# When a bias table is loaded, where three weight splits stand, and a sync loop written out, in a DiT-style MoE layer on one core

**Profiler page.** One profiled execution on the slowest core, in us unless ns is written; L12 is line 12 of the kernel. 1 busy time (PEld: TensorE's weight loads), 2 busy tenths in 40 slices (PEclk: granted clock), 3 DMA queues, 4 the chain that ended last, 5 costly groups with the idle time before them and its releaser, 6 DMA issues.

```text
span 1222.0 us, 24025 instructions
## 1 busy us (share of the span) xinstructions
PE 1019.0 (83%) x9242; PEld 430.0 (35%) x9242; DVE 273.4 (22%) x691; ACT 250.5 (20%) x489; POOL 67.5 (6%) x96
## 2 busy tenths in 40 slices
PE   6999899989966799999877867787997789776675
PEld 3877655453311244434312311232332124211111
DVE  1577555262100011111100100011111011100002
ACT  2531255232211122222211211121221112111111
POOL 0112035410000000000000000000000000000000
PEclk9999899999988799999978976898999789977777
DMA  9998563789999955999999999999999999999994
GB/s 343 398 376 241 141 271 98 294 323 422 420 421 421 421 247 216 414 421 421 420 421 420 421 421 421 421 421 422 420 421 420 421 421 387 420 421 422 421 420 191
DMA packets 75928, 454.69 MB, mean 372 GB/s; under 512 B 8996, under 2 KB 11044, under 8 KB 26600
## 3 DMA queue, kind: packets, MB, share of 16 engines
q1 hardware_dynamic: 70680, 435.11, 87.4%
q0 software_dynamic: 5168, 18.48, 4.4%
HBM read 452.51 MB, written 1.05 MB: 371 GB/s over the span
## 4 chain that ended last, share of the span: by engine, by line
DMA 37%; PE 31%; SPq 22%; issue 5%; DVE 3%; ACT 2%; POOL 1%; DVEq 0%; ACTq 0%; POOLq 0%
SPq L303 18%; DMA warena<-in_w_down 11%; DMA warena<-in_w_gu 11%; PE psum L866 10%; PE psum L899 6%; DMA work<-in_w_down 4%; DMA parena<-in_w_gu 4%; PE psum L671 4%; DMA h<-in_w_ada 2%; DMA parena<-in_w_down 2%; PE psum L814 2%; PE psum L800 2%; DMA warena<-in_w_qkv 1%; SPq L326 1%; PE psum L643 1%
## 5 line engine op out<-in xcount | busy, mean ns | idle before, releaser
L866 PE MATMUL psum<-warena,work 128*32 128x512 f32 x1776 | 257.8, 697 | 64.5 <-DMA warena<-in_w_gu 64.5
L866 PE MATMUL psum<-parena,work 128*32 128x512 f32 x984 | 141.4, 684 | 36.2 <-DMA parena<-in_w_gu 36.2
L1430 DVE TENSOR_SCALAR work<-psum 128x256 f32<-128x256 f32 x47 | 20.0, 425 | 662.0 <-PE psum L866 662.0
L866 PEld LDWEIGHTS psum<-warena,work 128*32 128x32 f32 x1776 | 52.7, 116 | 243.8 <-DMA warena<-in_w_gu 150.0
L899 PE MATMUL psum<-warena,work 128*32 128x256 f32 x1600 | 106.6, 392 | 33.3 <-DMA warena<-in_w_down 25.2
L1112 ACT ACTIVATE work<-work 128x256 f32<-128x256 f32 x47 | 19.6, 416 | 490.2 <-DVE work L1430 490.2
L899 PE MATMUL psum<-parena,work 128*32 128x256 f32 x1008 | 65.7, 389 | 13.3 <-DMA parena<-in_w_down 9.0
L866 PEld LDWEIGHTS psum<-parena,work 128*32 128x32 f32 x984 | 28.9, 115 | 135.8 <-DMA parena<-in_w_gu 79.8
L899 PEld LDWEIGHTS psum<-warena,work 128*32 128x32 f32 x1600 | 44.5, 110 | 79.8 <-DMA warena<-in_w_down 36.9
L814 PE MATMUL psum<-work 32*128 32x256 f32 x768 | 60.7, 434 | 0.6 <-ACT work L1121 0.6
L1112 ACT ACT_TABLE_LOAD x47 | 60.3, 1283 | 1.3 <-issue 0.5
(11 more groups left out here) (215 smaller groups left out, 1062.6 us busy)
## 6 DMA issues: line engine op xcount, KB each, us to landing
warena<-in_w_gu SPq DMA_DIRECT2D x144, 1024.0 KB, 26.7
parena<-in_w_gu SPq DMA_DIRECT2D x89, 1024.0 KB, 26.2
warena<-in_w_down SPq DMA_DIRECT2D x76, 1024.0 KB, 26.1
parena<-in_w_down SPq DMA_DIRECT2D x39, 1024.0 KB, 26.7
work<-in_w_gu SPq DMA_DIRECT2D x23, 1024.0 KB, 27.2
work<-in_w_down SPq DMA_DIRECT2D x13, 1024.0 KB, 26.9
warena<-in_w_ada SPq DMA_DIRECT2D x16, 512.0 KB, 11.6
warena<-in_w_qkv SPq DMA_DIRECT2D x4, 2048.0 KB, 32.1
```

What stands on the lines that cost most here:

```text
L866: mm = pe.matmul(gate_up[part_rows(q)], xgT[:, k % PC, k // PC, :], gate_and_up(unit[k], q), start=False, stop=(k == KC - 1))
L1430: dve.tensor_scalar(gate_sb, psum[:, GATE_UP, 0:PW], LIMIT, None, ALU.min).then_inc(swiglu, 1)
```

**Starting point.**

| | us or share |
|---|---|
| median of 3 runs | 1225.25 (1224.6 to 1225.57) |
| the profiled execution | 1223.79 |
| its span | 1222.0 |
| PE (TensorE) busy | 1019.0, 83% |
| DVE (VectorE) busy | 273.4, 22% |
| DMA, mean over the span | 372 GB/s |
| stretch 60:100 | DMA share 0.91, 337 GB/s |
| stretch 120:140 | DMA share 0.90, 241 GB/s; PE busy 16.75 of 20, granted clock 0.83 |
| stretch 140:162 | DMA share 0.00 |
| stretch 200:240 | DMA share 0.67, 248 GB/s |
| stretch 420:500 | DMA share 0.67, 276 GB/s; PE busy 78.54 of 80 |
| stretch 500:700 | DMA share 1.01, 420 GB/s; PE busy 169.99 of 200 |
| bias loads issued | at 105.82 |

**Computes.**

```python
sh1, sc1, g1, sh2, sc2, g2 = jnp.split((silu_c @ w_ada[i] + b_ada[i])[:, None, :], 6, axis=-1)
hc = modulate(rms_norm(ctx, norm_g[i, 0]), csh1, csc1)
h = modulate(rms_norm(x, norm_g[i, 0]), sh1, sc1)
q, k, v = [split_heads(t) for t in jnp.split(h @ w, 3, axis=-1)]
kc, vc = [split_heads(t) for t in jnp.split(hc @ w[:, D_MODEL:], 2, axis=-1)]
y = neighbourhood_attention(q, k, v, kc, vc, rpb[j]) @ w_o[j]   # scores + rpb bias, softmax, values
x = x + g1 * rms_norm(y, norm_g[i, 1])
x = x + g2 * rms_norm(moe(modulate(rms_norm(x, norm_g[i, 2]), sh2, sc2), *moe_w), norm_g[i, 3])
# moe: for each of 32 experts, its tokens: (clamped SwiGLU of xb @ w_gu + b_gu) @ w_down + b_down
```

**Change tried.** The two bias loads get one more wait: `ada_step` 3 x 9 + 5, which is the end of ring step (3, 4). Splits 10, 11 and 12 move from ring steps (3, 2), (3, 5), (3, 7) to (3, 1), (3, 3), (3, 6). The sync engine's loop over experts 2 to 29 becomes straight code with constant expert numbers, and the wait for the same unit of the expert before compares with a constant instead of a register.

```diff
         SPLITS_AT = {(0, 4): (1,), (0, 6): (2,), (0, 7): (3,), (1, 2): (4,), (1, 5): (5,), (1, 7): (6,),
-                     (2, 2): (7,), (2, 5): (8,), (2, 7): (9,), (3, 2): (10,), (3, 5): (11,), (3, 7): (12,)}
+                     (2, 2): (7,), (2, 5): (8,), (2, 7): (9,), (3, 1): (10,), (3, 3): (11,), (3, 6): (12,)}
...
             sp.wait_ge(proj_ps, 16)
 
+            sp.wait_ge(ada_step, 3 * (KC + 1) + 5)
             for a in range(2):
                 row = WIN_ROWS - 1 - 2 - a
                 sp.dma_start(bias[GRID_W * a:GRID_W * (a + 1)], rpb[:, :, row:row + BROWS, :]).then_inc(bias_in, 16)
...
-                    sp.wait_ge(unit_in[u], landed)
+                    sp.wait_ge(unit_in[u], 16 * e)
                     load_unit(sp, e, start, u)
-                sp.reg_add(landed, landed, 16)
-
-            landed = sp.alloc_register("landed")
-            sp.reg_mov(landed, 16)
+
             sp.wait_ge(blocks_ready, 1)
             load_expert(1, UNITS, range(PLACES - UNITS, UNITS))
-            rounds = (E - 2) // CYCLE
-            with sp.Fori(0, rounds) as i:
-                for r in range(2, CYCLE + 2):
-                    load_expert(sp.snap(CYCLE * i + r), UNITS * r % PLACES, range(UNITS))
-            for e in range(CYCLE * rounds + 2, E):
+            for e in range(2, E):
                 load_expert(e, UNITS * e % PLACES, range(UNITS))
```

**Effect.** Run time went down by 0.73%.

The kernel after takes 1215.34 us (median of 5 runs, 1215.13 to 1216.98), the kernel before 1225.25. The ratio of their runs is 0.9927, with a 95% interval of 0.9911 to 0.9942: faster by 0.73%. By the ratio that is 8.9 us of 1225.25, where the sum of the forecast was 5.7: right in direction, and too small by about 3 us. In the profiled executions the span went from 1222.0 to 1215.0.

What follows compares the result with a forecast made beforehand. The prediction took a chain of TensorE and VectorE, not bytes, to bound the kernel around the change. It summed 5 us at the last adaLN sum and 0.7 us from the loop to -5.7 us: 1219.6 us, range 1216.0 to 1224.0.

Steps and rivals of the forecast that it cites:

- the sum of the forecast: Whole kernel: 5 us from the last adaLN sum and 0.7 us from the sync loop, together -5.7 us.
- the 5 us forecast: Last adaLN sum: with the bias held back it starts near 130.5 instead of 135.4, and the 5 us reach the end.
- the late step 11 of the projections: TensorE projections: step 11 starts only at 127.12, takes 8.31 us, because split 11 comes only at 125.76; steps would end at 129.4.
- The bias still comes in time: Bias loads: issued near 122.5, landed by 149 even at 26.3 us; the second scores, about 150, would wait for them.
- the way to a slower kernel: Bias lands later, scores wait some 5 us, written-out instructions cost a few 5.29 us holes: 1229 us; slower given 0.06.
- one term: Ring part: later bias load and moved splits together bring the last adaLN sum forward, 5 us.
- The step that failed: Sync engine's loop: writing it out removes a 5.29 us hole, worth 0.7 us; the queue is full at the other jumps.
- The second term: Sync engine's loop written out: 0.7 us, from the DMA rate's dip from 421 to 364 over 5 us.

**Why the prediction was right in direction and too small.**

**The main cause: the bias table no longer loads beside the adaLN ring.** The prediction said that the ring of 512 KB loads starved under the two 1.5 MB bias loads, that VectorE's splits came late by it, and that TensorE then waited. That held. Ring loads issued behind the bias took 8.6 to 12.5 us to land before; with the bias held back, eleven of the last twelve took 3.6 to 5.4. The last adaLN sum moved from 135.43 to 131.15, and the first expert's preparation by 4.2 us. With the bias wait and the moved splits but the old loop the kernel took 1219.0 us, 0.9956 of before (0.9936 to 0.9976), so 5.4 us, near the 5 us forecast. With the bias wait alone, splits and loop as before, it took 1219.63 us (0.9971, 0.9955 to 0.9987), 3.5 us by the ratio. The Trainium skill says in "DMA: Bandwidth & Descriptors", section "Issuing engines are not separate DMA queues", that transfers of different issuing engines interleave on the same 16 DMA engines; this trace agrees, since two bias loads on the sync engine's queue about doubled the time to landing of ring loads on GpSimd's.

**What the wait was made of.** The prediction counted the late step 11 of the projections, with its 8.31 us, as one loss. It was two: some 3.2 us in which TensorE waited for its weights, and 2.9 us because the step then ran at a granted clock of 0.50 (126 to 130 us). With the bias held back, alone or in the whole change, steps 9 to 11 ran in one piece of 16.4 us and both were gone. And the 5 us were not sure in any one execution: the last ring load, issued 1.2 us ahead of the bias, still ran beside it. It took 7.2 us in the kernel after, and the sum came 1.8 us later than with the bias wait alone (131.15 for 129.35). In one run with bias wait, moved splits and old loop it took 8.8 us, TensorE was idle for 3.3 us, the sum ran at the lower clock, and nothing was left of the gain.

**The bias still comes in time.** The prediction allowed it 26.3 us and a landing by 149. It took 17.2 us, and VectorE waited for it until 144.4, still ahead of the second scores at 150.7. Right, and with room to spare. Of the way to a slower kernel that the prediction named, the first half did happen, a later landing (144.4 for 137.6) and a wait of 6.60 us on the first scores, but nothing hung on it; the stalls of written-out instructions did not.

**The splits' share was not separated, and would have been misjudged.** The prediction put the later bias load and the three moved splits into one term. With only the bias wait added, split 11 already ends at 122.5, in time, and the kernel takes 1219.63 us (0.9971). With only the splits moved the kernel is 3.3 us slower, 1227.36 us (1.0027, 1.0012 to 1.0042): TensorE finishes its steps and idles from 129.5 to 137.6 waiting for the starved ring, its granted clock is at the lower of its two levels behind that, and the sum takes 3.78 us for 1.87. That is 1.9 us; the sum also started 2.2 us later, because the last ring loads took longer in that run, for a reason that is open. Whether the moved splits help or harm beside the later bias load is not settled (0.9956 with them, 0.9971 without, the intervals overlap).

**The step that failed: the loop was priced at 0.7 us and is worth 3.5.** The prediction took one stall of 5.29 us behind a jump back of the sync engine's loop, where the rate dipped to 364 GB/s, counted the lost bytes, and called the other jumps free since the queue was full there. With the loop written out and nothing else changed the kernel took 1220.75 us, 0.9971 of before (0.9959 to 0.9983), 3.5 us (2.1 to 5.0). The straight code with the loop's own register arithmetic and as many instructions (0.9922, 0.9909 to 0.9936), and straight code with waits on registers (0.9928 and 0.9934), run like the kernel after (0.9927), and the loop with bias wait and moved splits at 0.9956 (0.9936 to 0.9976); so neither code size nor registers are the cost, but the jumps. "Runtime: NRT & Kernel Launch", section "Instruction fetch mechanics", in the Trainium skill says that a taken branch whose target is outside the sequencer's small window must fetch it by DMA before going on. The traces agree: with the loop of four rounds the sync engine of the kernel before stalls three times behind its branch, for 5.07 to 5.29 us, with two rounds once, for 5.33, without a loop never, and in each stall a packet of that engine's instructions is fetched.

**Where the rest of the loop's cost sits.** It doesn't show as lost bytes per second: the DMA share is 1.01 and the rate 419 to 422 GB/s around the later jumps. It shows in the tail of each load. Every 1 MB load gives 16 landing signals, and TensorE waits for all. At expert 31 the last of a unit's signals trailed the eighth by 4.4 us before, and by 1.95 us with only the loop written out. This trail is 2.5 of the 3.8 us by which the last unit came earlier in those two traces. A mean rate over all 16 engines can't show it. From the preparation of the first expert to the last signal the five kernels with a loop took 951.9 to 952.7 us and the five without 948.6 to 950.6.

How a jump makes the trail longer is open. It isn't the number of jumps alone: with two rounds for four the trail at expert 31 was 4.33 us, as with the full loop. Nor is it the number of instruction fetches alone. The queue had 26 packets of 8 KB before (0.31 us each) and 16 after, but seven of these ten come with the loop's amount of code and only three with its jumps: the straight code with the loop's instructions has 23. There the spread from first to last signal at expert 24 rose too, to 6.7 us, from 5.0 in the kernel after and against 9.1 with the loop, yet the trail at expert 31 (2.90 us) and the time were as in the kernel after. The attempt to add fetches alone failed, since most of the added instructions were not in the compiled kernel.

**The sum.** Forecast: 5 + 0.7 = 5.7 us. Measured: 5.4 for the ring part and 3.5 for the loop part, together 8.9, and 0.9956 x 0.9971 = 0.9927 is the ratio of the whole. That the first came so near is in part luck: its interval is 2.9 to 7.8 us. The second term was wrong by a factor of five.

**What to carry to other kernels.**

When two queues feed the same DMA engines, hold back the bulk load that has slack until the small loads on the critical path are out, and check the slack by when its first reader could wait. Here the bulk was issued 1.2 us behind the last small load, which then took 6.3 to 8.8 us; holding it back longer was not tried. Before you feed an engine early, see whether the next thing it needs is late anyway: here the idle time only gathered into one piece, with the lower clock behind it. In a DMA-bound stream look at when the last share of each load lands, not only at bytes per second: a rate of 421 GB/s in both kernels hid some 2.5 us, and a loop in the queue that issues the loads cost more than the bytes lost in its visible stall.

**What the runs showed of the hardware.**

- With TensorE's work moved earlier and nothing else changed the kernel was slower by 0.27%. TensorE was idle for 8.1 us (129.5 to 137.6), the granted clock behind that was at its lower level (0.53 as the mean of the next stretch), and the next four matmuls took 3.78 us for 1.87; the rest of the loss was a later last ring load.
- The kernel with the later bias, moved splits and old loop varied from 1216.8 to 1224.2 us between runs. In the slowest the last 512 KB ring load landed after 8.79 us, where the kernel after had 7.16; TensorE was idle for 3.3 us, and the granted clock was 0.61 as the mean of the stretch. In the kernel after it was idle for 1.7 us at the same place, and the clock stayed at 1.00.
- A jump back in the sync engine's queue stopped that queue for 5.07 to 5.33 us, with one 8 KB packet of its instructions fetched in each stop.
- The 16 landing signals of one 1 MB load lay up to 9.3 us apart in a stream that ran at 421 GB/s, and up to 6.7 us where the issuing queue had no loop.
